# Final sum of a two-layer mixture-of-experts step: the first full tile's pair rows are multiplied ahead of the fifth tile's turn

**Profiler page.** One profiled execution on the slowest core, in us unless ns is written; L12 is line 12 of the kernel. 1 busy time (PEld: TensorE's weight loads), 2 busy tenths in 40 slices (PEclk: granted clock), 3 DMA queues, 4 the chain that ended last, 5 costly groups with the idle time before them and its releaser, 6 DMA issues. The chain is left out here.

```text
span 1078.8 us, 18728 instructions
## 1 busy us (share of the span) xinstructions
PE 918.3 (85%) x7252; PEld 670.2 (62%) x7252; DVE 413.1 (38%) x952; ACT 285.4 (26%) x591; POOL 269.6 (25%) x423
## 2 busy tenths in 40 slices
PE   6999998976997878795689999769869988898775
PEld 5888877964554555453687878269745555555543
DVE  5156773354111111111768776752551111110114
ACT  5356662231111111110532111362311111111103
POOL 0900000013342244211053443220133332342110
PEclk8999999986999999898689999989969998998998
DMA  8522111776999999992834543316859999999936
GB/s 232 173 41 52 41 41 40 269 303 240 383 415 418 418 415 413 417 418 108 275 81 123 139 115 86 88 56 235 359 205 383 414 417 417 417 416 418 420 146 248
DMA packets 111700, 277.70 MB, mean 257 GB/s; under 512 B 35404, under 2 KB 73628, under 8 KB 86986
## 3 DMA queue, kind: packets, MB, share of 16 engines
q1 hardware_dynamic: 96054, 253.74, 61.7%
q0 software_dynamic: 11424, 17.87, 4.6%
q10 hardware_dynamic: 4132, 4.86, 1.9%
HBM read 266.25 MB, written 27.45 MB: 272 GB/s over the span
## 5 line engine op out<-in xcount | busy, mean ns | idle before, releaser
L1948 DVE COPY areaB<-ps 128x512 f32<-128x512 f32 x66 | 45.7, 692 | 372.7 <-PE ps L1931 372.7
L1914 PE MATMUL ps<-ring,areaB 128*64 128x256 f32 x640 | 159.6, 407 | 30.5 <-issue 26.8
L1915 PE MATMUL ps<-ring,areaB 128*64 128x256 f32 x640 | 160.2, 407 | 0.0
L1914 PEld LDWEIGHTS ps<-ring,areaB 128*64 128x64 f32 x640 | 90.4, 146 | 75.1 <-issue 34.0
L1960 POOL DMA_INDIRECT pair_rows<-areaB,idx x66 | 67.6, 1024 | 276.2 <-DVE areaB L1948 267.9
L1939 ACT ACTIVATE v_rows<-ps 128x256 f32<-128x256 f32 x66 | 25.4, 384 | 287.5 <-PE ps L1915 287.5
L1915 PEld LDWEIGHTS ps<-ring,areaB 128*64 128x64 f32 x640 | 90.4, 146 | 0.0
L1015 PE MATMUL ps<-conv_x_high,pw_halves 128*128 128x272 f32 x512 | 89.6, 295 | 0.9 <-DVE areaS L1219 0.9
L1955 POOL DMA_INDIRECT areaC<-h_rows,idx x66 | 68.7, 1040 | 55.8 <-issue 45.3
L1936 ACT ACTIVATE areaB<-ps 128x512 f32<-128x512 f32 x66 | 39.4, 597 | 149.4 <-PE ps L1906 149.4
L1931 PE MATMUL ps<-ring,areaB 128*64 128x512 f32 x320 | 76.2, 593 | 1.6 <-DVE areaB L1945 1.6
(11 more groups left out here) (351 smaller groups left out, 1791.9 us busy)
## 6 DMA issues: line engine op xcount, KB each, us to landing
ring<-in_w_gate SPq DMA_DIRECT2D x40, 1024.0 KB, 22.1
ring<-in_w_up SPq DMA_DIRECT2D x40, 1024.0 KB, 28.4
ring<-in_w_down SPq DMA_DIRECT2D x40, 1024.0 KB, 27.8
areaA<-in_w_gate SPq DMA_DIRECT2D x12, 1024.0 KB, 19.5
areaA<-in_w_up SPq DMA_DIRECT2D x12, 1024.0 KB, 25.9
wring<-in_w_down SPq DMA_DIRECT2D x12, 1024.0 KB, 22.7
h_T<-in_w_gate SPq DMA_DIRECT2D x12, 1024.0 KB, 19.9
h_T<-in_w_up SPq DMA_DIRECT2D x12, 1024.0 KB, 26.0
```

Of the source, the lines that this page charges most:

```text
L1914: pe.matmul(ps[0:CAP, 2 + odd, 0:F], rows, ring_gate(ws)[:, k, :], start=(k == 0), stop=(k == KT - 1))
L1915: mm = pe.matmul(ps[CAP:P, 2 + odd, 0:F], rows, ring_up(ws)[:, k, :], start=(k == 0), stop=(k == KT - 1))
L1948: return v.tensor_copy(rows_out[:, s, :], ps[:, 5 + odd, :])
```

**Timings so far.**

| | before |
|---|---|
| median of three runs | 1081.15 us |
| profiled execution: its own time, its span | 1080.51 us, 1078.8 us |
| TensorE matmul busy | 918.3 us (85%) |
| VectorE busy | 413.1 us (38%) |
| ScalarE busy | 285.4 us (26%) |
| DMA, mean over the span | 257 GB/s |
| mean granted TensorE clock | 0.931 |

**Computes.**

```python
for e in range(N_EXPERTS):
    hid = jax.nn.silu(h @ w_gate[e]) * (h @ w_up[e])
    out = out + combine[:, e:e + 1] * (hid @ w_down[e]).astype(jnp.float32)
...
xp = xp + m[:n_prompt_tok].reshape(xp.shape)
xs = xs + m[n_prompt_tok:].reshape(xs.shape)
y_prompt = rms_norm(xp, final_norm_g)
y_sample = rms_norm(xs, final_norm_g)
```

**Change tried.** For i = 0 (the sample tile) the turn of the fifth tile's x no longer follows the pair products. It follows those of i = 1, the first full tile. The wait before it is the same one, for the sample tile's sum. The other instructions and their order stay.

```diff
                         mm.then_inc(turned, 1)
-                        if i + 4 < NT:
-                            pe.wait_ge(summed, i + 1)
-                            turn_x(i + 4)
+                        if 1 <= i < NT - 3:
+                            pe.wait_ge(summed, i)
+                            turn_x(i + 3)
```

**Estimate beforehand.** The prediction took the last stage's tail to be bound by a chain from TensorE to VectorE. Starting VectorE's second full sum near 1064.1 in place of 1066.30 saves 2.2 us, giving 1079.0 us, between 1076.9 and 1081.0.

**After the run.** The edit hardly moved the run time (-0.36%).

The changed kernel takes 1076.77 us, the median of 19 runs (1073.59 to 1081.16), against 1080.34 us of the kernel before, also 19 runs (1077.02 to 1085.29). The ratio is 0.9964 with a 95% interval from 0.9952 to 0.9976: 0.36% faster, by 3.9 us (2.6 to 5.2, the ratio's distance from 1 times 1080). The prediction was 1079.0 us, between 1076.9 and 1081.0.

The account below looks back on a forecast made before the run.

Parts of the forecast that it names:

- The sum over the new order, 2.2 us: Last stage: four products fill TensorE's wait, so VectorE's second full sum starts near 1064.1 in place of 1066.30 us.
- That the first full tile's rows have landed when TensorE is done with the sample tile: Loads in the last stage: the second load took 5.1 us, so it landed between 57.8 and 58.6.
- That ScalarE's root and the last landing would be the next limits: VectorE's next waits: root ready at 1062.64, last tile multiplied by 1069.0, asked for at 1069.3; either could cost 1 us.
- No work is added or removed. The sum is 1066.30 - 1064.1 = 2.2 us: Whole gain, from VectorE's second full sum starting earlier and kept to the end: 2.2 us, or 0.2%.
- The strongest way to a slower kernel: First full tile's rows land at 1064 or so, the turn behind them: 1083.2 us; over 0.3% slower: 0.04.

**Why the prediction was wrong, and where it was right.**

The prediction said 1079.0 us, 2.2 us less than before, within 0.3%; measured were 1076.77 us and a ratio of 0.9964 (0.9952 to 0.9976), just outside the range given. The main cause of the measured gain is the one it named: in the new order VectorE's sums start 2.2 us earlier. The sum was too small by about 1.3 us, and a falling TensorE clock is the likeliest source of the rest, though not a shown one. Part of the miss is neither: the prediction started from 1081.15 us, the median of three runs of the kernel before, and 19 runs gave 1080.34. That is 0.8 of the 2.2 us between 1079.0 and 1076.77.

**The sum over the new order, 2.2 us: right.** It said that TensorE would multiply the first full tile's pair rows while VectorE adds the sample tile, in place of waiting for that and turning the fifth tile first. Measured from the stage's first turn of x to VectorE's last pass, the stage took 25.33 us before, and 23.09 and 23.22 us in two further traces of the changed kernel: 2.24 and 2.11 us less. With the fifth tile's turn left out of the old order, the stage was 1.79 us shorter and the runs 1.6 us (0.4 to 2.8) faster: taking 2 us off the way to these products does show in the time.

**That the first full tile's rows have landed when TensorE is done with the sample tile: right in three traces of four.** It took their landing from the median of three loads, 5.1 us, which put it about 8.7 to 9.5 us after the stage's start. With these products right behind the sample tile's, they landed 9.2 to 9.3 us after the stage's start in three traces and 10.2 us in one, where TensorE waited 0.91 us for them and the stage was 23.94 us. That one was the profiled execution of the changed kernel, so the first pair of traces showed only 1.39 us.

**That ScalarE's root and the last landing would be the next limits: right, and as near as it said.** In its sum VectorE waits for ScalarE's root of the sample tile; it did, for 0.94 us, in two traces of the changed kernel. In one of these the last tile's rows came 0.13 us too late. Putting the turn later still gained nothing more: the stage stayed at 23.08 us.

**"No work is added or removed. The sum is 1066.30 - 1064.1 = 2.2 us": the step that failed, as too small.** It priced the 1.4 us in which TensorE waited for VectorE as a wait alone, with every instruction behind it at full clock, as the trace of before showed there, and it has no term for executions in which the clock is lower. Three measurements of the change gave 3.9, 2.9 and 3.6 us, a mean of 3.5, about 1.3 more than the 2.2 us of the order. Weighted by their intervals they give 3.5 us (2.6 to 4.4, an estimate), which leaves 2.2 outside. With the turn put still later, which also closes the 1.4 us of idle time, the gain was 2.7 us (1.1 to 4.3). The runs point to the granted TensorE clock for the rest:

- With the wait for the sample tile's sum kept and only the turn moved, TensorE was idle 1.53 us in the trace; in that time the clock fell to 0.50 of full speed (1.2 in place of 2.4 GHz), four products took 3.46 us in place of 1.96, and the stage was 26.05 us. With the same idle time filled by unused products the clock stayed at 1.00, the stage was 24.54 us, and the ratio was 0.9954 (0.9934 to 0.9974) in place of 0.9984 (0.9964 to 1.0004). The Trainium skill, page "TensorE: Matmul & The Clock Gate", section "HAM oscillation — how this bites in real kernels", describes this pattern for a kernel with longer waits: TensorE waits between groups of products, its clock is halved, and the next group starts slow. The trace agrees with the pattern, at 1.53 us of waiting.
- With the order of before and the idle time filled by 1.31 us of unused products, the stage was 25.32 us in the trace, as without them, and yet the kernel was 2.8 us faster (0.8 to 4.9). Work added inside a wait cannot do that if the chain always runs at full clock; but this is 12 runs, and the interval only just leaves out no gain.
- With the idle time stretched to 2.71 us the clock was at half from 1058 to 1064 us and cost 2.7 us beyond the longer wait.

The one other reordering was no faster: exchanging two turns that nothing waits for gave 1.0001 (0.9990 to 1.0011).

What stays open: no trace of the kernel before, or of the one with two turns exchanged, caught the fall. Of the four traces with 1.4 to 1.5 us of idle time one did, and an idle stretch of 1.71 us in a trace of the changed kernel, where TensorE waited for the last tile's rows, did not. That the kernel before pays for it in some executions is inferred from the times of the filled kernels, and how often is not measured. The sizes do not close either: 2.8 us for the filled old order and 2.2 us for the new order would make 5.0, where the change brings 3.5, and 5.0 us (2.8 to 7.1) for the filled kernel with the wait kept is more than its stage and the observed fall add up to. The intervals leave room for about 1 us of clock and do not show that it is the clock. The mean granted clock of the runs does not settle it either: it was 0.9293 over the 12 runs with the filled old order, against 0.9274 over the 27 of the kernel before beside them, but also 0.9297 against 0.9279 with the fifth tile's turn left out, where the idle time stays. A gain ahead of the output stage is not ruled out: the stage began at 1046.8 to 1049.2 us in the traces of the old order and at 1045.2, 1048.1 and 1053.4 us in three of the changed kernel, a spread that would hide 1 us. Behind the stage there is none: from VectorE's last pass to the end of the span it is 4.3 to 4.4 us in every trace.

The strongest way to a slower kernel, named with 1083.2 us, was that the first full tile's rows would land at 1064 us. That is 14.9 us into the stage. In no trace did they come nearly so late; even the late landing, at 10.2 us, cost only 0.85 us.

**What to carry to other kernels.**

An engine stands idle where the next instruction in its order waits for another engine: put one there that waits for nothing, price it by the chain behind it, and check the next two limits (here ScalarE's root and the last load), since they decide how much is kept. Where the change also closes an idle stretch of TensorE, allow for the clock in the range, even if the one profiled execution shows full clock: other executions may not. A fall cost 1.5 us in one trace here and 2.7 us in another. One trace is one draw of landing times and clock; two further traces of the same kernel moved the stage's gain here from 1.4 to 2.2 us.

**What was not expected of the hardware.**

In one execution the granted clock fell within an idle stretch of TensorE of 1.53 us and was 0.50 from 1060 to 1062 us, while stretches of 1.44 and 1.45 us in three other traces, and one of 1.71 us in a fourth, left it at 1.00. So the length of the idle time alone does not say whether the clock falls. With five products added whose result nobody reads, the kernel before was 0.26% faster (0.9974, 0.9955 to 0.9993). The Trainium skill, page "TensorE: Matmul & The Clock Gate", section "What's actually happening", says that the clock is granted by how busy TensorE has been of late. The trace agrees where the clock fell within 1.53 us of idle time.
